# Normalised rows kept in their own order, gathered with every eighth column as stationary operand

## What was changed

`x1hi` and `x1lo` are written in the order of the row's channels. The gathers pick channels `k, 8 + k, ...` themselves: their stationary operand is 128 elements, one in every eight (32 bytes apart). The halves, their order on each engine and all waits stay as they are.

```diff
-        def by_rows(t, m):
-
-            return t[:, m, :].rearrange("p (q k) -> p q k", k=KD)
-
-        def by_blocks(t, m):
-
-            return t[:, m, :].rearrange("p (k q) -> p q k", k=KD)
+        def row_block(t, m, k):
+
+            return t[:, m, :].rearrange("p (q k) -> p k q", k=KD)[:, k, :]
...
-                    act.activation(by_blocks(x1hi, m), by_rows(x1, m), ACT.Copy, scale=tiny[:, 4 + m:5 + m]).then_inc(hi_ready, 1)
+                    act.activation(x1hi[:, m, :], x1[:, m, :], ACT.Copy, scale=tiny[:, 4 + m:5 + m]).then_inc(hi_ready, 1)
...
-                    dve.scalar_tensor_tensor(by_blocks(x1lo, m), by_rows(x1, m), tiny[:, 4 + m:5 + m], by_blocks(x1hi, m).bitcast(F32),
+                    dve.scalar_tensor_tensor(x1lo[:, m, :], x1[:, m, :], tiny[:, 4 + m:5 + m], x1hi[:, m, :].bitcast(F32),
                                              ALU.mult, ALU.subtract).then_inc(lo_ready, 1)
...
-                            ins = pe.matmul(gathered(k, True), src[:, m, k * P:(k + 1) * P], pick[0][:, m, :], start=(n == 0), stop=(n == 3))
+                            ins = pe.matmul(gathered(k, True), row_block(src, m, k), pick[0][:, m, :], start=(n == 0), stop=(n == 3))
...
-                            ins = pe.matmul(bank[half][:, j * 256:(j + 1) * 256], src[:, m, k * P:(k + 1) * P],
+                            ins = pe.matmul(bank[half][:, j * 256:(j + 1) * 256], row_block(src, m, k),
                                             pick[d % 2][:, m, :], start=(n == 0), stop=(n == 3))
```

## What the kernel has to compute

```python
h = rms_norm(x, g_norm2) * (1.0 + sc2) + sh2          # (256, 1024)
# router: the best group of 4, then the best two of its 8 experts
for e in range(32):
    ye = (jax.nn.silu(h @ w_gate[e]) * (h @ w_up[e])) @ w_down[e]   # 1024 -> 256 -> 1024
    out = out + comb[:, e:e + 1] * ye                 # comb is 0 for rows that did not choose e
```

## Where the time went without the edit

| | us |
|---|---|
| three runs: lowest, median, highest | 544.0, 545.39, 548.41 |
| the profiled execution, its time | 544.5 |
| its span | 542.8 |
| TensorE matmul busy | 442.2 (81%) |
| TensorE weight load busy | 308.5 (57%) |
| VectorE busy | 249.6 (46%) |
| ScalarE busy | 165.1 (30%) |

### One profiled run, no edit

One profiled execution on the slowest core, in us unless ns is written; L12 is line 12 of the kernel. 1 busy time (PEld: TensorE's weight loads), 2 busy tenths in 40 slices (PEclk: granted clock), 3 DMA queues, 4 the chain that ended last, 5 costly groups with the idle time before them and its releaser, 6 DMA issues.

```text
span 542.8 us, 8569 instructions
## 1 busy us (share of the span) xinstructions
PE 442.2 (81%) x3433; PEld 308.5 (57%) x3433; DVE 249.6 (46%) x606; ACT 165.1 (30%) x314; POOL 108.8 (20%) x43
## 2 busy tenths in 40 slices
PE   1659999999899976699699699999776766669683
PEld 0339999878889654599598575444423132313231
DVE  1350520347758647777943844546503232323023
ACT  4044445562654536443326211111100010100013
POOL 3018886531260003134620000000000000000000
PEclk9959999999899998699798899999978698979898
DMA  8989955626548786904759659999999999998982
GB/s 291 410 225 352 317 157 189 199 80 228 190 148 330 277 330 207 309 2 165 304 223 400 265 196 357 396 414 386 411 422 424 422 423 420 425 420 328 426 327 82
DMA packets 53791, 161.13 MB, mean 297 GB/s; under 512 B 5770, under 2 KB 31475, under 8 KB 41715
## 3 DMA queue, kind: packets, MB, share of 16 engines
q1 hardware_dynamic: 53040, 159.44, 77.3%
q10 hardware_dynamic: 642, 1.08, 0.5%
q0 software_dynamic: 64, 0.02, 0.0%
HBM read 159.47 MB, written 1.05 MB: 296 GB/s over the span
## 4 chain that ended last, share of the span: by engine, by line
PE 57%; DMA 20%; DVE 12%; SPq 4%; ACT 3%; issue 2%; ACTq 0%; DVEq 0%
PE bank L1739 21%; PE bank L2111 13%; DMA ring<-in_w_expert_up_dram 6%; DMA ring<-in_w_ada_dram 4%; DMA ring<-in_w_expert_down_dram 3%; DMA extra<-in_w_expert_up_dram 3%; DMA fifth<-in_w_expert_up_dram 3%; PE bank L2000 3%; PE bank L2128 3%; DVE probs L1292 2%; PE bank L1710 2%; PE bank L2077 2%; PE bank L1839 1%; SPq L627 1%; PE bank L2158 1%
## 5 line engine op out<-in xcount | busy, mean ns | idle before, releaser
L522 POOL TENSOR_TENSOR ring_lo<-ring,whi 128x2048 fp32r<-128x2048 f32 x22 | 102.2, 4652 | 160.4 <-ACT whi L789 160.4
L2111 PE MATMUL bank<-ring,xgT 128*32 128x512 f32 (+2 forms) x352 | 81.1, 658 | 23.1 <-DMA ring<-in_w_expert_up_dram 10.6
L2111 PEld LDWEIGHTS bank<-ring,xgT 128*32 128x32 f32 (+1 forms) x352 | 26.3, 129 | 76.3 <-issue 74.0
L2111 PE MATMUL bank<-extra,xgT 128*32 128x512 f32 (+2 forms) x112 | 51.2, 619 | 0.0
L2128 PE MATMUL bank<-ring,aT 128*32 128x512 f32 (+1 forms) x88 | 35.7, 676 | 18.0 <-DMA more<-in_w_expert_down_dram 17.1
L789 ACT ACTIVATE whi<-ring 128x2048 fp32r<-128x2048 f32 (+1 forms) x25 | 46.2, 1861 | 5.4 <-DMA ring<-in_w_in_dram 5.2
L1739 PE MATMUL bank<-whi,hThi 128*128 128x256 f32 (+1 forms) x144 | 42.0, 292 | 5.5 <-DVE ring_lo L1167 5.5
L1616 DVE SCALAR_TENSOR_TENSOR thg<-thg,bank 128x256 f32<-128x256 f32 x10 | 4.2, 422 | 87.8 <-ACT thg L1011 87.8
L1739 PE MATMUL bank<-ring_lo,hThi 128*128 128x256 f32 (+1 forms) x144 | 41.9, 291 | 0.0
L1739 PE MATMUL bank<-whi,hTlo 128*128 128x256 f32 (+1 forms) x144 | 41.8, 291 | 0.0
L2111 PE MATMUL bank<-fifth,xgT 128*32 128x512 f32 (+1 forms) x80 | 41.6, 680 | 0.0
(11 more groups left out here) (364 smaller groups left out, 1038.2 us busy)
## 6 DMA issues: line engine op xcount, KB each, us to landing
ring<-in_w_ada_dram SPq DMA_DIRECT2D x24, 1024.0 KB, 9.4
ring<-in_w_expert_gate_dram SPq DMA_DIRECT2D x21, 1024.0 KB, 11.0
ring<-in_w_expert_up_dram SPq DMA_DIRECT2D x21, 1024.0 KB, 13.2
ring<-in_w_in_dram SPq DMA_DIRECT2D x16, 1024.0 KB, 9.0
more<-in_w_expert_down_dram SPq DMA_DIRECT2D x14, 1024.0 KB, 15.8
ring<-in_w_expert_down_dram SPq DMA_DIRECT2D x9, 1024.0 KB, 15.6
extra<-in_w_expert_down_dram SPq DMA_DIRECT2D x7, 1024.0 KB, 12.2
extra<-in_w_expert_gate_dram SPq DMA_DIRECT2D x6, 1024.0 KB, 9.7
```

The source lines that it names most:

```text
L522: eng.tensor_tensor(lo[:, w], chunk(kind, n)[:, w], hi[:, w].bitcast(F32), ALU.subtract).then_inc(wlo_pool if by_pool(kind, n) else wlo_dv ...
L2111: ins = pe.matmul(bank[2 + pb][rows_of, part.start * FF:part.stop * FF], xgT[d % 2][:, k, pb * P + j * width:pb * P + (j + 1) * width], pa ...
```

## Expected

The prediction took the seam between token mixer and experts to be bound by latency, a chain of ScalarE and VectorE waits. Sum: 545.4 - 1.0 - 0.7 + 0.4, perhaps 0.5 us less, about 543.6 us, between 540.5 and 547.5 us.

## On the chip

Slower: a run takes 2.0% more time than it did.

The changed kernel took 557.62 us (median of 4, 555.36 to 558.35) against 546.9 us for the kernel before (median of 4, 544.0 to 549.95): a ratio of 1.0204, 95% interval 1.0171 to 1.0238. The profiled execution took 555.36 us, with a span of 553.6 us. The change made the kernel slower, by about 2% in this comparison.

The account below looks back on a forecast made before the run.

Parts of the forecast that it names:

- a far load takes at most twice as long and stays hidden: Gathers: spread weight load mostly hides behind 256 columns; 0 to 10 ns for each of 96 gathers, up to 1 us.
- the way to the other side: Gathers: spread load costs four times as much, 60 to 110 ns in each of 96, 551 us; slower by over 1%: 0.12.
- The gain ahead of the router: Writes of the first high and low half, before the router logits: path shorter by about 1.0 us on ScalarE, 0.7 on VectorE.
- The further 0.5 us: Ahead of the gathers: idle time shrinks, perhaps 0.5 us more gained.
- No slack before the transfers take over, and some after: Stretch with the 96 gathers before 381 us: TensorE busy 67.00 of 67.00 us, DMA at 360 GB/s against 421 later.
- a start gained early reaches the end: From the seam to the kernel's end: the gained start should reach the end, since transfers begin as buffers come free.

## Afterwards

### Why the prediction was wrong

The forecast was 543.6 us, in a range of 540.5 to 547.5 us, with the change inside 1%. The kernel took 557.62 us, and 552.87 us in a second measurement, against 546.9 and 545.71 us for the kernel before.

**Main cause.** The gathers are matmuls with 128 stationary and 256 moving columns, and their weight load now reads one fp32 element in every 32 bytes (a far load). Such loads follow each other every 240 ns and can't hide behind a matmul of 119 ns, so the matmuls start every 240 ns. With the far reads alone (writes as before) the kernel took 553.9 us against 546.65; with the new writes alone (reads of adjoining elements) it took 543.92 us. Of the 160 gathers, 96 are early, ahead of the point from which TensorE waits for expert weights. The last 64 of these stand in eight steps between the experts' products and took 15.24 us in place of 7.72, 118 ns more each; 0.7 us of that came back in the matmuls right behind these steps, so that about 106 ns a gather reach the sum. Transfers are not what slows them: in a step from 311.4 to 313.5 us the pairs of gathers started 0.48 us apart, as elsewhere, while the DMA queues moved 0 GB/s.

**The step that failed: a far load takes at most twice as long and stays hidden, so it costs 0 to 10 ns a gather and up to 1 us in all.** The 96 early gathers lost 10.0 us, 104 ns each. The factor of two was taken from scattered writes of ScalarE and VectorE (about 2.0 us against the 1.14 and 1.28 us that the new writes took), a rate of other engines in the other direction. It came out about right, and that was luck. What failed is the hiding: the prediction took an adjoining load to need well under 119 ns, because the matmuls hid it. That gives only an upper bound, and twice that bound is 238 ns. The trace of the kernel before even has rows that price the load. The router's matmuls have as large a stationary operand of adjoining elements, but only 36 moving columns to hide it:

```profile
291.18 1.43 PE L2021 MATMUL bank<-wr,x1T 128*128 128x36 f32 x12
```

```profile
291.08 1.42 PEld L2021 LDWEIGHTS bank<-wr,x1T 128*128 128x128 f32 x12
292.42 0.42 PEld L1727 LDWEIGHTS bank<-ident,x 128*128 128x128 f32 x4
```

The first of the twelve loads starts at 291.08 us and the next group's first at 292.42, which is 112 ns a load, at a granted clock of 1.00. So an adjoining load fills nearly all of the 119 ns. As an estimate from these rows, a load of twice 112 ns stands out by 105 ns, 10 us for 96 gathers. That this meets the 10.0 us so closely is in part chance, as the loss was uneven: 24 ns a gather in the first sixteen, 129 in the next sixteen, 118 in the other 64. The Trainium skill, "TensorE: Matmul & The Clock Gate", section "LDWEIGHTS (loading the stationary operand)", puts a load at its columns divided by 1.2, in nanoseconds, which is an estimate of 107 ns for 128 columns. The 112 ns of the adjoining loads agree with it; for the far load the measurement, 240 ns, decides.

**What was named as the way to the other side is what happened, by another factor.** The prediction said there that a far load costs four times as much, stands out by 60 to 110 ns in each of 96 gathers and brings the kernel to 551 us, and gave slower by over 1% a chance of 0.12. The place and the price of a gather were right (104 ns). Four times is not what was measured: from 112 to 240 ns is about twice. The 551 us were low against 552.87 and 557.62 because they held nothing for the lower clock around the slow gathers, told below, and counted the whole gain of the writes. The chance was too small.

**Distance in bytes, not gaps as such.** With every second element (8 bytes) the loads' median was 195 ns and the kernel took 543.66 us; with every fourth (16 bytes) 329 ns and 553.66 us; with every eighth (32 bytes) 337 ns. The step lies between 8 and 16 bytes. The Trainium skill, "Advanced Engine Details and Errata", section "SBUF Cachelines", says that SBUF has lines of 16 bytes and that at least two hits on a line are needed to absorb the access latency. By that rule every second element is free and every fourth is not, and the runs agree, in the time and in the loads.

**The first gathers cost more than their own slowdown.** From the first gather to the first gate and up product the changed kernel took 11.13 us in place of 7.98, a loss of 3.15 us. The first sixteen lost 0.39 us (3.76 in place of 3.37) and two steps of eight lost 2.06 us. The three groups of small matmuls between these steps took 1.78 us in place of 1.09, without being touched. Their clock was lower. These are the changed kernel's stretches of 2 us from 308 to 320 us:

```profile
308.00:310.00 2.00, 2.00 (x11) 2.00 (x9) 1.05 (x6) 0.00 (x0) 0.00 (x0) 0.50 0.55 234
310.00:312.00 2.00, 1.40 (x8) 1.16 (x7) 1.19 (x3) 1.02 (x2) 0.00 (x0) 0.96 0.00 0
312.00:314.00 2.00, 2.00 (x10) 1.87 (x10) 0.73 (x2) 0.42 (x1) 0.00 (x0) 0.89 0.00 0
314.00:316.00 2.00, 2.00 (x10) 1.75 (x10) 0.61 (x5) 0.60 (x2) 0.00 (x0) 0.50 0.00 0
316.00:318.00 2.00, 2.00 (x11) 1.59 (x12) 0.68 (x3) 0.00 (x0) 0.00 (x0) 0.50 0.04 8
318.00:320.00 2.00, 2.00 (x12) 1.15 (x10) 1.87 (x4) 0.00 (x0) 0.00 (x0) 0.50 0.00 0
```

The third value from the end is the granted clock: 0.50 is 1.2 GHz. It stands in the three stretches from 314 to 320 us, behind the first sixteen gathers and a step of eight, all paced by far loads; the second step of eight, from 315.3 us, already runs in it. The kernel before was granted 1.00 (2.4 GHz) from 310 to 320 us. Over the whole stretch of the first gathers the four profiles with far early reads (two of them of the changed kernel) were granted 0.67, 0.50, 0.50 and 0.50, the four without 0.79, 0.81, 1.00 and 1.00. The first gate and up product, itself untouched, then took 7.87 to 8.48 us in the four with far early reads (8.48 in the first profile of the changed kernel), and 7.06 us in all four without. That makes another 0.8 to 1.4 us of the loss. Later far loads did not bring the low clock: the changed kernel was granted 1.00 from 326.0 to 385.8 us, where eight steps of gathers stand between long products. That the slow gathers bring the low clock is shown as a pairing in eight profiles, not by a run that changes the clock alone.

**The gain ahead of the router was right in direction and came out between just under half and nearly the whole.** The forecast was 1.7 us. From the start of the last VectorE pass of the mixer to the first gather the kernel before took 15.10 us. Of six profiles with the new writes two took 13.48 and 13.49 us, 1.6 us less, and the four others 13.88 to 14.31 us, 0.8 to 1.2 us less. In those four the last twenty router matmuls took 3.68 to 4.12 us, in place of 2.87 before and 3.14 in the profile with adjoining reads, and VectorE then waits for them and no longer for the high half. They ran at a lower granted clock: 0.74 to 0.80 from that mixer pass to their end, against 0.91 before. The new writes can't be the only reason, as the profile with scattered writes and far reads has 0.81 there; the cause stays open. The new writes took 1.14 and 1.28 us, where 1.2 to 1.35 us were estimated. The further 0.5 us hoped for from a shorter idle time ahead of the gathers was there in two profiles and more than that, though by the clock and not by idle time: with adjoining and with every second element the stretch of the first gathers took 6.57 and 6.61 us at a granted clock of 1.00, in place of 7.98 us at 0.79. With adjoining early and far late reads it took 7.85 us at 0.81, and with far early reads 11.13 to 11.28 us.

**No slack before the transfers take over, and some after: right.** From the last mixer pass to the gate and up product after which TensorE waits for weights the changed kernel took 93.29 us in place of 83.13, a net loss of 10.2 us, of which about 1 us came back behind it (167.77 us to the end in place of 168.72). Far reads only in the late 64 gathers cost nothing that the time shows: 543.08 us, 2.6 us below the kernel before on the same chip, while adjoining reads throughout gave 543.92 us, 2.7 us below it on another chip; and this although TensorE was busy 6.2 us more in 94.7 us. The 96 early gathers pay, the 64 late ones don't, as the prediction had it. That a start gained early reaches the end holds in one profile out of two: with every second element the 3.0 us gained up to that product were kept (168.41 us from there on, 168.72 before), with adjoining reads 2.3 of the 3.0 us were lost again behind it (170.99 us). Why is not known.

**The size is known less well than the cause.** 10.7 us and 7.2 us were measured for the same kernel. The profiles, taken from the last mixer pass on, give a net loss of 10.2 us less the 0.95 to 1.2 us that come back, 9 us, between the two. Ahead of that pass, where the kernels are the same, the profiles differ by up to 4.3 us, and why stays open.

### What to carry to other kernels

Look at the distance in bytes with which a stationary operand is read: here 8 bytes between fp32 elements were free, and 16 bytes doubled the time from matmul to matmul, from 119 to 233 ns. If a layout has to be scattered once, do it where it is written once (four writes, 0.7 to 0.9 us each, half of them off the path), not where it is read 160 times. And when a cost hides behind another, the matmul that hides it gives only an upper bound. Look for a place where the same cost stands beside something shorter, as the weight loads of the router's 36 column matmuls do here, before saying how much it may grow unseen.

### What the runs showed of the hardware that was not expected

The pace of the far loads does not follow TensorE's clock. In the step from 343 to 345 us at a granted clock of 1.00 a pair starts every 0.48 us; this is a step of the changed kernel at a granted clock of 0.50:

```profile
315.89 0.68 PE L2073 MATMUL bank<-pick,x1lo 128*128 128x256 f32 x2
316.37 0.69 PE L2073 MATMUL bank<-pick,x1hi 128*128 128x256 f32 x2
316.86 0.69 PE L2073 MATMUL bank<-pick,x1lo 128*128 128x256 f32 x2
```

A pair every 0.48 to 0.49 us again. A matmul with adjoining reads took 211 ns at the low clock (sixteen in 3.37 us) and 119 ns at the high one. So at the low clock the far load adds only about 24 ns to a gather (3.76 us for sixteen, at a mean granted clock of 0.55), and at 2.4 GHz it adds about 120: load and matmul overlap, and the longer of the two sets the pace.

Adjoining loads do follow the clock. In the second profile of the changed kernel the router's loads, of adjoining elements, run at a granted clock of 0.50 from 292 us on:

```profile
292.88 2.47 PEld L2017 LDWEIGHTS bank<-wr,x1T 128*128 128x128 f32 x11
295.22 0.55 PEld L2035 LDWEIGHTS bank<-gt2bc,ident 128*128 128x128 f32 x2
```

Eleven loads in 2.34 us are 213 ns each, against the 112 ns at 1.00.
